# Four plain up blocks in place of six in layer 1, with VectorE's order at the change of kinds altered, and two slabs moved in layer 0's attention

## The chip, the cores and the metric

The kernel runs on one core of one Trainium2 chip. The metric is device time in microseconds (us), the median of several runs. Inputs and outputs are float32.

## What is computed

Two layers of a transformer trunk over 512 tokens of 1024 features. Layer 0 has attention within a sliding window (16 heads, with sinks), layer 1 a differential attention (8 heads). Each is followed by the same feed-forward part:

```python
D_MODEL, SEQ, D_FF, CONV_W = 1024, 512, 2816, 3

def conv_ffn(h, w_up, conv_w, conv_b, w_down):
    a, gate = jnp.split(h @ w_up, 2, axis=-1)
    a = lax.conv_general_dilated(a, conv_w[:, None, :], window_strides=(1,), padding=[(CONV_W - 1, 0)],
                                 dimension_numbers=('NWC', 'WIO', 'NWC'), feature_group_count=D_FF) + conv_b
    return (jax.nn.silu(a) * gate) @ w_down

def reference(...):
    for i in range(2):
        x = x + attention_i(rms_norm(x, attn_norm[i]))
        x = x + conv_ffn(rms_norm(x, ffn_norm[i]), ffn_w_up[i], ffn_conv_w[i], ffn_conv_b[i], ffn_w_down[i])
    return rms_norm(x, final_norm)
```

## The kernel before, in words

**Products.** Each float32 operand is split into a high part (`_hi`, a copy that ScalarE rounds) and a low part (`_lo`, the rest, which VectorE works out). `hi_lo` makes three matrix products of them on TensorE: low by high, high by low, high by high (L775 to L777). So before TensorE can use a weight or an activation, ScalarE must have made its high part and then VectorE its low part.

**The up product.** The 2816 columns of each half of `w_up` are cut into 22 blocks of 128. A block gives 128 rows of the convolution's input `a` and 128 of the gate, for 512 tokens. There are two kinds:
- A *plain* block (`up_pair` on TensorE) is 48 products of 128 x 512: 2 halves x 8 chunks of features x 3. It works on `h`, the stream times its gain but without the normalisation. That factor, `rstd`, comes later, and `gate` on VectorE multiplies it in.
- A *fast* block (`seven_products`) makes the same from seven products of quarters in place of eight (Winograd's form of Strassen's product), 7 x 4 x 3 = 84 products of 128 x 256. It needs seven operands made from the *normalised* activations: B11, B21, B22 and the sums T1 to T4. It also needs sums of weight columns, which GpSimd's DMA queue prepares in DRAM (`sum_step`), and a fourth sum that GpSimd adds up block by block (`fourth_sum`, L740 and L745), from which ScalarE and VectorE make `s_hi` and `s_lo` (`fourth_high`, `fourth_low`).

`PLAIN = (6, 6)` says how many plain blocks each layer has ahead of its fast ones. They cover the time in which VectorE makes the operands: `normed_h` (eight operations that write the normalised activations into `hn`), `t_source` (four, the sources of T1, T3, T2, T4) and `op_low` (seven low parts, after ScalarE's `op_high`).

**The order** on every engine is the order of the code, written out by hand. Each engine waits on semaphores. `gate(l, s, f)` stands for block f and is six operations on VectorE; its last one needs the SiLU of ScalarE. `low_w(up, s, f)` makes the low part of block f's weights, `seven_low` that of a fast block's, in two halves. SyncE loads the weights of block f into the buffer of block f - 2 as soon as the low part of that one is made (`load`, `load_seven`). TensorE's waits at the change of kinds are these:

```python
            def seven_products(l, s, f):
                pe.wait_ge(wlo_done, nth(l, f) * 2 - 1)
                ...
                product(l, f, at, 0, *part(1), "B11")
                product(l, f, at + 1, 0, *part(2), "B21")
                pe.wait_ge(wlo_done, nth(l, f) * 2)
                product(l, f, at, 1, *part(4), "T3").then_inc(first_bank, 1)
                ...
                pe.wait_ge(s4lo_done, nth(l, f))
                product(l, f, at + 3, 0, s4_hi[:, :], s4_lo[:, :], "B22").then_inc(products_done, 1)
```

The first fast block's `fourth_low` waits for the last plain block's gate (`u_done`).

**Layer 0's attention** goes over 4 units (`u`) of heads and 4 tiles of tokens (`t`). TensorE fills the time between a unit's small steps (`scores_a`, `probs_a`, `values_a`, `fill_qk`) with *slabs* of the next projections, later of the output projection (`out_ahead`, one slab is three products of 128 x 512); `run(slabs, k)` runs k of them. `values_a(u, t)` waits for the low part of the tile's probabilities and for VectorE to have taken the tile before out of the same bank (`olo_done`, `ot_lo` at L2266). `unit_a_before_last` is unit 2.

## Time and profile before

| | |
|---|---|
| median of 3 runs | 1104.6 us (1104.48 to 1105.83) |
| the profiled execution | 1105.43 us |
| its span | 1103.6 us |
| TensorE (PE) busy | 1092.1 us, 99% |
| VectorE (DVE) busy | 858.6 us, 78% |
| ScalarE (ACT) busy | 573.5 us, 52% |
| GpSimd (POOL) busy | 154.9 us, 14% |

The span is the time between the first and the last instruction in the trace. A matmul's row lasts until its result is written, so that matmuls in a row overlap; what one costs TensorE is the distance from its start to the start of the next. The same holds to a smaller degree for VectorE, where one operation's end may overlap the next one's start by some 0.08 us.

### The profile page before, as it was taken

Reading aid. Unit: us, or ns where it says so; the run is one execution under the profiler, and the core shown is the slowest. Engines: PE = TensorE matmul, PEld = TensorE weight load, DVE = VectorE, ACT = ScalarE, POOL = GpSimd, SP = SyncE. Lnnn points to the kernel's source line nnn. Section 1 sums busy time; section 2 is a strip of 40 time slices with the busy share of each in tenths; the row PEclk is TensorE's granted clock in tenths of the full one; section 3 lists DMA queues with packets and bytes.
Section 4 is the critical chain, followed back from the end, with each engine's and each line's share of the span. In section 5 each row is a group of like instructions: output and inputs, shape, how many; then the busy total and the mean of one; then the engine's idle time right before and its main releaser. Section 6 shows DMA issues by size and latency. Waiting matters only on the chain.

```text
span 1103.6 us, 18360 instructions
## 1 busy us (share of the span) xinstructions
PE 1092.1 (99%) x6696; PEld 992.6 (90%) x6696; DVE 858.6 (78%) x1406; ACT 573.5 (52%) x1096; POOL 154.9 (14%) x148
## 2 busy tenths in 40 slices
PE   8999999999999999999999999999999999999997
PEld 8999888899999988888999999788889999998886
DVE  6898868999999953337787888848999999975335
ACT  6888644355545433335666676645344554443334
POOL 1111110133233100001111110000133333200000
PEclk9999999999999999999999999999999999999999
DMA  6767598434444222228878681033334444333322
GB/s 199 184 170 174 124 221 199 119 109 142 118 124 143 86 96 95 95 95 224 190 197 170 174 170 60 1 114 102 100 96 144 143 137 118 101 96 98 101 101 96
DMA packets 170986, 144.08 MB, mean 131 GB/s; under 512 B 13657, under 2 KB 155190, under 8 KB 170934
## 3 DMA queue, kind: packets, MB, share of 16 engines
q1 hardware_dynamic: 161694, 109.84, 33.1%
q0 software_dynamic: 9216, 33.56, 15.4%
q8 instruction: 31, 0.51, 0.2%
q14 instruction: 21, 0.17, 0.0%
q10 hardware_dynamic: 24, 0.01, 0.0%
HBM read 141.29 MB, written 35.65 MB: 160 GB/s over the span
## 4 chain that ended last, share of the span: by engine, by line
PE 92%; DVE 4%; ACT 2%; issue 1%; DMA 1%; SPq 1%; DVEq 0%; ACTq 0%
PE ps L775 23%; PE ps L777 23%; PE ps L776 23%; PE ps L851 15%; PE ps L892 2%; PE ps L1074 2%; PE ps L1093 1%; PE ps L953 1%; DMA raw<-in_a_w_in 1%; ACT w_hi L1440 1%; DVE w_lo L2025 0%; DVE h_lo L2057 0%; DVE xT L2389 0%; DVE x_tok L2751 0%; DVE ssacc L2050 0%
## 5 line engine op out<-in xcount | busy, mean ns | idle before, releaser
L777 PE MATMUL ps<-h_hi,w_hi 128*128 128x256 f32 (+1 forms) x704 | 219.8, 312 | 0.0
L775 PE MATMUL ps<-h_hi,w_lo 128*128 128x256 f32 (+1 forms) x704 | 219.7, 312 | 0.0
L776 PE MATMUL ps<-h_lo,w_hi 128*128 128x256 f32 (+1 forms) x704 | 219.7, 312 | 0.0
L2025 DVE TENSOR_TENSOR w_lo<-raw,w_hi 128x512 fp32r<-128x512 f32 (+2 forms) x172 | 150.6, 901 | 11.5 <-ACT w_hi L1440 11.4
L1440 ACT ACTIVATE w_hi<-raw 128x512 fp32r<-128x512 f32 (+2 forms) x172 | 130.7, 792 | 34.4 <-PE ps L777 28.1
L776 PEld LDWEIGHTS ps<-h_lo,w_hi 128*128 128x128 f32 x704 | 134.4, 191 | 7.6
L775 PEld LDWEIGHTS ps<-h_hi,w_lo 128*128 128x128 f32 x704 | 134.4, 191 | 7.5
L777 PEld LDWEIGHTS ps<-h_hi,w_hi 128*128 128x128 f32 x704 | 134.4, 191 | 7.4
L851 PE MATMUL ps<-w_hi,h_lo 128*128 128x384 f32 x368 | 126.1, 343 | 0.5 <-DVE w_lo L2025 0.4
L2421 DVE TENSOR_TENSOR u_lo<-u_all,u_hi 128x512 fp32r<-128x512 f32 x44 | 30.4, 691 | 123.4 <-ACT u_hi L1732 123.4
L2486 DVE TENSOR_TENSOR w_lo<-raw,w_hi 128x1536 fp32r<-128x1536 f32 x64 | 125.9, 1973 | 0.0
L851 PE MATMUL ps<-w_hi,h_hi 128*128 128x384 f32 x368 | 125.8, 342 | 0.0
L851 PE MATMUL ps<-w_lo,h_hi 128*128 128x384 f32 x368 | 125.5, 341 | 0.0
L775 PE MATMUL ps<-u_hi,w_lo 128*128 128x512 f32 (+1 forms) x304 | 104.9, 345 | 0.1
L776 PE MATMUL ps<-u_lo,w_hi 128*128 128x512 f32 (+1 forms) x304 | 104.8, 345 | 0.0
L777 PE MATMUL ps<-u_hi,w_hi 128*128 128x512 f32 (+1 forms) x304 | 104.7, 345 | 0.0
L1732 ACT ACTIVATE u_hi<-u_all 128x512 fp32r (+1 forms) x44 | 27.6, 631 | 142.1 <-PE ps L777 142.1
L740 POOL TENSOR_TENSOR raw<-raw 128x512 f32<-128x512 f32 x32 | 61.8, 1932 | 274.5 <-DMA raw<-w_sums 274.5
L851 PEld LDWEIGHTS ps<-w_hi,h_lo 128*128 128x128 f32 x368 | 69.2, 188 | 5.1 <-DVE v_lo L2080 2.9
L851 PEld LDWEIGHTS ps<-w_hi,h_hi 128*128 128x128 f32 x368 | 69.3, 188 | 0.8
L851 PEld LDWEIGHTS ps<-w_lo,h_hi 128*128 128x128 f32 x368 | 69.2, 188 | 0.3
L775 PE MATMUL ps<-w_hi,u_lo 128*128 128x512 f32 x176 | 68.6, 390 | 0.0
(252 smaller groups left out, 2501.6 us busy)
## 6 DMA issues: line engine op xcount, KB each, us to landing
w_sums<-in_ffn_w_up POOLq DMA_DIRECT2D x64, 512.0 KB, 7.0
raw<-in_ffn_w_up SPq DMA_DIRECT2D x56, 512.0 KB, 4.8
raw<-in_ffn_w_down SPq DMA_DIRECT2D x44, 512.0 KB, 3.2
raw<-w_sums SPq DMA_DIRECT2D x32, 512.0 KB, 5.7
raw<-in_b_w_in SPq DMA_DIRECT2D x24, 512.0 KB, 6.7
raw<-in_ffn_w_up SPq DMA_DIRECT2D x32, 256.0 KB, 3.0
raw<-in_a_w_in SPq DMA_DIRECT2D x3, 1024.0 KB, 7.3
raw<-in_a_w_out SPq DMA_DIRECT2D x2, 1536.0 KB, 11.6
```

What stands on the lines that cost most here:

```text
L740: pool.tensor_tensor(raw[:, s, 5 * QC:6 * QC], raw[:, s, 3 * QC:4 * QC], raw[:, s, QC:2 * QC], ALU.add)\
L775: pe.matmul(out_, a_lo, b_hi, start=start, stop=False)
L776: pe.matmul(out_, a_hi, b_lo, start=False, stop=False)
L777: return pe.matmul(out_, a_hi, b_hi, start=False, stop=stop)
L851: ins = pe.matmul(ps[:, pj(u, t), 0:UW], a[:, kc, tok], b[:, kc, :], start=(kc == kc0 and m == 0), stop=(kc == kc1 and m == 2))
L892: ins = pe.transpose(ps[:, bank, c * P:(c + 1) * P], i, ident[:, :])
L1074: ins = pe.matmul(ps[:, s_bank(t) + e, 0:n], a[rows, 0, q], b[rows, 1, 0:n], start=(m == 0), stop=(m == 2))
L1440: act.activation(w_hi[:, s, at], raw[:, s, at], ACT.Copy).then_inc(hi_done, 1)
L1732: act.activation(u_hi[:, s, :], u_all[:, bass.ds(f, 1), :], ACT.Copy).then_inc(uhi_done, 1)
L2025: dve.tensor_tensor(w_lo[:, s, at], raw[:, s, at], w_hi[:, s, at].bitcast(F32), ALU.subtract).then_inc(lo_done, 1)
L2421: dve.tensor_tensor(u_lo[:, s, :], u_all[:, bass.ds(f, 1), :].rearrange("p a b -> p (a b)"), u_hi[:, s, :].bitcast(F32), ALU.subtract).the ...
L2486: dve.tensor_tensor(w_lo[:, s, at], raw[:, s, at], w_hi[:, s, at].bitcast(F32), ALU.subtract)\
```

## The change

In layer 1 four up blocks are plain and eighteen fast, in place of six and sixteen. From the gate of block 0 on, VectorE's operations stand in another order: all eight `normed_h` after the first gate, then the second gate, all the B operands and all four sources of T, and only then the third gate. T4's low part stands ahead of the last plain gate and not inside it. ScalarE's order follows. In layer 0's attention, unit 2, TensorE runs one slab ahead of `values_a(u, 1)` that ran behind it, and one ahead of `values_a(u, 2)` that ran behind it.

```diff
-PLAIN = (6, 6)
+PLAIN = (6, 4)
@@ TensorE, unit_a_before_last
-                run(slabs, 5)
+                run(slabs, 6)
                 values_a(u, 1)
-                run(slabs, 1)
                 scores_a(u, 3)
                 probs_a(u, 2)
                 fill_qk("A", u + 1, 0)
                 fill_qk("A", u + 1, 1)
                 run(slabs, 2)
                 fill_qk("A", u + 1, 2)
+                run(slabs, 1)
                 values_a(u, 2)
-                run(slabs, 2)
+                run(slabs, 1)
                 probs_a(u, 3)
@@ ScalarE, feed_forward
-                op_high(l, "B11")
+                if p > 4:
+                    op_high(l, "B11")
                 block(p - 4, 0)
+                if p == 4:
+                    block(p - 3, 1)
+                    op_high(l, "B11")
                 op_high(l, "B21")
                 op_high(l, "B22")
-                block(p - 3, 1)
+                if p > 4:
+                    block(p - 3, 1)
                 seven_high(l, 0, p)
@@ VectorE, feed_forward
                 if p > 4:
                     gate(l, 0, p - 6)
                     low_w(up, 0, p - 4)
-                normed_h(l, range(HK))
-                if p > 4:
+                    normed_h(l, range(HK))
                     gate(l, 1, p - 5)
                     low_w(up, 1, p - 3)
-                normed_h(l, range(HK, KC))
-                op_low(l, "B11")
+                    normed_h(l, range(HK, KC))
+                    op_low(l, "B11")
                 gate(l, 0, p - 4)
                 low_w(up, 0, p - 2)
+                if p == 4:
+                    normed_h(l, range(KC))
+                    gate(l, 1, p - 3)
+                    low_w(up, 1, p - 1)
+                    op_low(l, "B11")
                 op_low(l, "B21")
                 op_low(l, "B22")
                 t_source(l, 0, "T1", "B12", "B11")
-                gate(l, 1, p - 3)
-                low_w(up, 1, p - 1)
+                if p > 4:
+                    gate(l, 1, p - 3)
+                    low_w(up, 1, p - 1)
                 t_source(l, 1, "T3", "B22", "B12")
...
                 op_low(l, "T1")
-                gate(l, 1, p - 1, lambda: op_low(l, "T4"))
+                if p == 4:
+                    op_low(l, "T4")
+                gate(l, 1, p - 1, (lambda: op_low(l, "T4")) if p > 4 else None)
                 fourth_low(l, p)
```

In the rows of the order below, `w_lo` of 2048 columns is `low_w`, `u_all<-xT` is `normed_h`, the six operations from `normed<-ps,rstd` to `u_all<-gated,normed` are a gate, `u_lo`, `b_ops` and `h_lo` of 1024 columns are the low parts of operands, and `u_all<-u_all` is a source of T. On VectorE, layer 1, from the low part of block 2's weights on, there stood before:

```order
L2025 TENSOR_TENSOR w_lo<-raw,w_hi 128x2048
L2454 SCALAR_TENSOR_TENSOR u_all<-xT,vecs,rstd 128x512 x4
L2430 TENSOR_TENSOR normed<-ps,rstd 128x512
L2431 TENSOR_SCALAR conv<-normed,vecs 128x512
L2432 SCALAR_TENSOR_TENSOR conv<-normed,vecs,conv 128x511
L2434 SCALAR_TENSOR_TENSOR conv<-normed,vecs,conv 128x510
L2439 TENSOR_TENSOR normed<-ps,rstd 128x512
L2441 TENSOR_TENSOR u_all<-gated,normed 128x512
L2025 TENSOR_TENSOR w_lo<-raw,w_hi 128x2048
L2454 SCALAR_TENSOR_TENSOR u_all<-xT,vecs,rstd 128x512 x4
L2475 SCALAR_TENSOR_TENSOR u_lo<-u_all,u_hi 128x1024
L2430 TENSOR_TENSOR normed<-ps,rstd 128x512
```

and there stands now:

```order
L2030 TENSOR_TENSOR w_lo<-raw,w_hi 128x2048
L2459 SCALAR_TENSOR_TENSOR u_all<-xT,vecs,rstd 128x512 x8
L2435 TENSOR_TENSOR normed<-ps,rstd 128x512
L2436 TENSOR_SCALAR conv<-normed,vecs 128x512
L2437 SCALAR_TENSOR_TENSOR conv<-normed,vecs,conv 128x511
L2439 SCALAR_TENSOR_TENSOR conv<-normed,vecs,conv 128x510
L2444 TENSOR_TENSOR normed<-ps,rstd 128x512
L2446 TENSOR_TENSOR u_all<-gated,normed 128x512
L2030 TENSOR_TENSOR w_lo<-raw,w_hi 128x2048
L2480 SCALAR_TENSOR_TENSOR u_lo<-u_all,u_hi 128x1024
L2480 SCALAR_TENSOR_TENSOR b_ops<-u_all,b_ops 128x1024 x2
L2469 TENSOR_TENSOR u_all<-u_all 128x4x256 x4
```

The second half of `normed_h` has moved ahead of the second gate, and where the third gate stood, behind the first operand's low part, all the other B operands and the four sources now come first.

Further on in VectorE's order, at the first fast weights (`w_lo` of 1536 columns, two halves) and the last plain block's gate, there stood before:

```order
L2486 TENSOR_TENSOR w_lo<-raw,w_hi 128x1536 x2
L2475 SCALAR_TENSOR_TENSOR h_lo<-u_all,h_hi 128x1024 x3
L2430 TENSOR_TENSOR normed<-ps,rstd 128x512
L2431 TENSOR_SCALAR conv<-normed,vecs 128x512
L2432 SCALAR_TENSOR_TENSOR conv<-normed,vecs,conv 128x511
L2434 SCALAR_TENSOR_TENSOR conv<-normed,vecs,conv 128x510
L2475 SCALAR_TENSOR_TENSOR h_lo<-u_all,h_hi 128x1024
L2439 TENSOR_TENSOR normed<-ps,rstd 128x512
L2441 TENSOR_TENSOR u_all<-gated,normed 128x512
L2493 TENSOR_TENSOR s_lo<-s_raw,s_hi 128x512
```

and there stands now:

```order
L2491 TENSOR_TENSOR w_lo<-raw,w_hi 128x1536 x2
L2480 SCALAR_TENSOR_TENSOR h_lo<-u_all,h_hi 128x1024 x4
L2435 TENSOR_TENSOR normed<-ps,rstd 128x512
L2436 TENSOR_SCALAR conv<-normed,vecs 128x512
L2437 SCALAR_TENSOR_TENSOR conv<-normed,vecs,conv 128x511
L2439 SCALAR_TENSOR_TENSOR conv<-normed,vecs,conv 128x510
L2444 TENSOR_TENSOR normed<-ps,rstd 128x512
L2446 TENSOR_TENSOR u_all<-gated,normed 128x512
L2498 TENSOR_TENSOR s_lo<-s_raw,s_hi 128x512
```

T4's low part has moved out of the gate to the three before it; `s_lo`, which is `fourth_low`, stays behind the gate.

On TensorE, in unit 2 of layer 0's attention, `ot_hi` with `w_lo` begins a slab, and `pt_hi` with `pt_lo` begins the products of `values_a(u, 1)`; the piece of the difference is

```order
 L776 MATMUL ps<-ot_lo,w_hi 128x512
 L777 MATMUL ps<-ot_hi,w_hi 128x512
+L775 MATMUL ps<-ot_hi,w_lo 128x512
+L776 MATMUL ps<-ot_lo,w_hi 128x512
+L777 MATMUL ps<-ot_hi,w_hi 128x512
 L775 MATMUL ps<-pt_hi,pt_lo 128x256
 L776 MATMUL ps<-pt_lo,pt_hi 128x256
```

with the same slab gone from its place behind the values; the piece at `values_a(u, 2)` reads alike.

## Rows read from the trace of the kernel before

**Rows 1.** The page: span, busy time, granted clock of TensorE in 40 slices.

```profile
span 1103.6 us, 18360 instructions
...
PE 1092.1 (99%) x6696; PEld 992.6 (90%) x6696; DVE 858.6 (78%) x1406; ACT 573.5 (52%) x1096; POOL 154.9 (14%) x148
...
PEclk9999999999999999999999999999999999999999
```

**Rows 2.** TensorE's timeline, layer 1: start, duration, operation.

```profile
792.50 0.39 PE L775 MATMUL ps<-h_hi,w_lo 128*128 128x512 f32 x1
...
814.26 0.28 PE L775 MATMUL ps<-u_hi,w_lo 128*128 128x256 f32 x1
...
823.04 0.39 PE L775 MATMUL ps<-b_ops,s_lo 128*128 128x256 f32 x1
...
824.70 0.39 PE L775 MATMUL ps<-u_hi,w_lo 128*128 128x256 f32 x1
...
976.00 0.71 PE L1352 MATMUL ps<-ident,xT 128*128 128x128 f32 x5
```

**Rows 3.** VectorE's timeline, same columns, in brackets idle time before it.

```profile
762.08 0.69 DVE L2430 TENSOR_TENSOR normed<-ps,rstd 128x512 f32<-128x512 f32 x1 [2.54 <-ACT rstd L1475]
...
768.70 2.73 DVE L2454 SCALAR_TENSOR_TENSOR u_all<-xT,vecs,rstd 128x512 f32<-128x512 f32 x4
771.35 0.69 DVE L2430 TENSOR_TENSOR normed<-ps,rstd 128x512 f32<-128x512 f32 x1
...
781.63 1.23 DVE L2475 SCALAR_TENSOR_TENSOR u_lo<-u_all,u_hi 128x1024 fp32r<-128x1024 f32 x1 [1.12 <-ACT u_hi L1749]
782.78 0.68 DVE L2430 TENSOR_TENSOR normed<-ps,rstd 128x512 f32<-128x512 f32 x1
...
786.99 2.29 DVE L2025 TENSOR_TENSOR w_lo<-raw,w_hi 128x2048 fp32r<-128x2048 f32 x1
789.19 2.36 DVE L2475 SCALAR_TENSOR_TENSOR b_ops<-u_all,b_ops 128x1024 fp32r<-128x1024 f32 x2
...
792.73 0.68 DVE L2430 TENSOR_TENSOR normed<-ps,rstd 128x512 f32<-128x512 f32 x1
...
799.14 5.81 DVE L2464 TENSOR_TENSOR u_all<-u_all 128x1024 f32<-128x1024 f32 x3
804.87 0.68 DVE L2430 TENSOR_TENSOR normed<-ps,rstd 128x512 f32<-128x512 f32 x1
...
810.14 3.42 DVE L2486 TENSOR_TENSOR w_lo<-raw,w_hi 128x1536 fp32r<-128x1536 f32 x2
813.48 3.49 DVE L2475 SCALAR_TENSOR_TENSOR h_lo<-u_all,h_hi 128x1024 fp32r<-128x1024 f32 x3
816.88 0.68 DVE L2430 TENSOR_TENSOR normed<-ps,rstd 128x512 f32<-128x512 f32 x1
...
822.29 0.69 DVE L2493 TENSOR_TENSOR s_lo<-s_raw,s_hi 128x512 fp32r<-128x512 f32 x1
```

**Rows 4.** GpSimd's timeline, layer 1.

```profile
797.22 3.15 POOL L740 TENSOR_TENSOR raw<-raw 128x512 f32<-128x512 f32 x1 [142.29 <-DMA raw<-w_sums]
...
806.92 1.29 POOL L740 TENSOR_TENSOR raw<-raw 128x512 f32<-128x512 f32 x1 [4.32 <-DMA raw<-w_sums]
```

**Rows 5.** VectorE's timeline in layer 0, the same three sources.

```profile
216.03 3.73 DVE L2464 TENSOR_TENSOR u_all<-u_all 128x1024 f32<-128x1024 f32 x3
```

**Rows 6.** TensorE's timeline, layer 0's attention.

```profile
106.36 0.35 PE L775 MATMUL ps<-pt_hi,pt_lo 128*128 128x256 f32 x1 [0.33 <-issue]
...
122.24 0.47 PE L775 MATMUL ps<-ot_hi,w_lo 128*128 128x512 f32 x1
```

**Rows 7.** Windows: stretch, length, busy us of PE, PEld, DVE, ACT, POOL.

```profile
105.00:122.00 17.00, 16.07 (x98) 13.51 (x97) 16.14 (x40) 12.85 (x45) 2.74 (x4) 1.00 0.66 126
```

**Rows 8.** VectorE's timeline, layer 0's attention.

```profile
121.23 0.87 DVE L2266 TENSOR_TENSOR ot_lo<-ps,ot_hi 64x256 fp32r<-64x256 f32 x2
```

## The prediction

> **What bounds the kernel now.** I read the page first. TensorE's granted clock is at its upper level, 2.4 GHz, in every slice, and VectorE is busy for 858.6 of 1103.6 us [rows 1]. That says little of the change of kinds, so I went to the timeline of TensorE there. Plain blocks 4 and 5 fill 792.50 to 814.26, 21.76 us for two, so 10.88 us for one. The first fast block starts at 814.26, its seventh product at 823.04, the second fast block at 824.70, and the sixteenth has ended by 976.00: (976.00 - 824.70) / 15 = 10.09 us for one [rows 2]. TensorE loses nearly nothing there. It is the bound, and whatever delays the start of the fast blocks delays the end.
>
> The third view is VectorE's timeline of the same stretch. The reader is to see two things in it. VectorE starts on block 0 only at 762.08, when the normalisation is known, and from there it has one idle piece of 1.12 us. And the two halves of the first fast weights' low parts start at 810.14, so that both are there at about 813.5, 0.8 us before TensorE wants them [rows 3]. Six plain blocks were just enough for VectorE to make the seven operand pairs. The question is what four do.
>
> **What the blocks give.** Two blocks change from 10.88 to 10.09 us: 2 x 0.79 = 1.6 us less TensorE time [rows 2]. That is all the change can win there: 0.14% of the run, less than the 0.2% (about 2.2 us) at which a measurement of this kernel can tell a difference.
>
> **What VectorE still has to do before the first fast block.** It starts at 762.08 as before, since blocks 0 and 1 keep their time. In the new order, with durations from start to start [rows 3]:
> - gate of block 0, with its short wait, and low part of block 2's weights: 768.70 - 762.08 = 6.62
> - eight `normed_h`: twice 771.35 - 768.70, so 5.30
> - gate of block 1: as 786.99 - 782.78, 4.21
> - low part of block 3's weights: 789.19 - 786.99, 2.20
> - low part of B11: 782.78 - 781.63, 1.15; of B21 and B22 with the source of T1: 792.73 - 789.19, 3.54
> - the sources of T3, T2 and T4: 3.65, from layer 0, where they run undisturbed in one row of 3.73 us [rows 5], less the 0.08 by which such rows overlap the next
> - gate of block 2: 4.21
> - the first half of block 4's low weights: half of 813.48 - 810.14, 1.67
>
> The sum is 32.55, so 794.6 at the earliest. GpSimd comes on top. Its sum of the fourth operand for the first fast block ran from 797.22, 7.9 us after VectorE was through with the weights two blocks before (786.99 + 2.29 = 789.28) [rows 3, 4]. Beside it the same three sources took 804.87 - 799.14 = 5.73 us and not 3.65: 2.08 us for GpSimd's pair of operations. The next one, at 806.92, lengthened a gate from 4.21 to 810.14 - 804.87 = 5.27: 1.06 us [rows 3, 4]. Both come before the first fast block in the new order too, at about 776.7 and 790, since SyncE's loads hang on the same two low parts. I charge 3.14 us, which gives 797.8.
>
> The Trainium skill (SBUF: State Buffer, Who interferes with whom) says that a VectorE operation with two SBUF inputs and a GpSimd operation that reads SBUF exclude each other, and that the later one stands still until the other is through. By that rule three GpSimd operations of 1.29 us would cost up to 3.9 in place of 3.1 us, and the forecast below would be 0.7 us higher; the rows' smaller price is the one used.
>
> **First wait.** Block 3 ends where block 4 started before, at 792.50. TensorE starts block 4 at about 797.9, 5.4 us late. Part of that, 0.9 us, can show one block earlier: block 3's low weights are ready at 762.08 + 6.62 + 5.30 + 4.21 + 2.20 + 2.08 + about 0.1 = 782.6, and TensorE wants them at 792.50 - 10.88 = 781.6. The sum is the same.
>
> **Second wait.** The seventh product comes 823.04 - 814.26 = 8.78 us after a fast block's start, so TensorE is there at 806.7. It needs `fourth_low`, which stands behind the last plain block's gate. VectorE: second half of the weights 1.67 (799.4), the low parts of T3, T2, T1 816.88 - 813.48 = 3.40 (802.8), of T4 a third of that, 1.13 (804.0), then from the gate's start to `fourth_low` 822.29 - 816.88 less the T4 that stood in between before, 4.28 (808.3), and 0.69 for itself: 808.9 [rows 3]. TensorE goes on at 809.0, 2.3 us late. The T operands themselves are ready just before they are wanted (T3 at 800.6, wanted 2.9 us after 797.9). That T4 now stands ahead of the gate costs nothing new: before, it stood inside it. ScalarE's T operands are no limit, since it has been waiting for VectorE's sources, and their sum lies 5 us earlier than VectorE wants them.
>
> **Sum.** From the seventh product to the second fast block 824.70 - 823.04 = 1.66: block 5 starts at 810.7. Before, 824.70 was followed by 15 blocks, now 810.7 by 17. The end moves by 810.7 + 2 x 10.09 - 824.70 = +6.1 us. The same from the parts: -1.6 + 5.4 + 2.3 = 6.1. What follows keeps its relations, since VectorE stands at the same operation relative to TensorE when block 5 starts as it did for block 7.
>
> **The sums of weight columns** that GpSimd's queue makes in layer 1's attention grow from 16 to 18 blocks of columns, an eighth more. GpSimd had been idle 142.29 us, all of it a wait for block 6's data, when it began on that block [rows 4]; an eighth of the time that the sums took is far less: nothing.
>
> **Layer 0's two slabs.** At 106.36 TensorE had been idle 0.33 us ahead of `values_a`, and a slab now fills that [rows 6]. Earlier scores, transposes and the second moved slab follow. But VectorE is busy 16.14 of the 17.00 us from 105 to 122 [rows 7], its small operations leaving only the gaps between dependent steps, and its last low part there ends at 121.23 + 0.87 = 122.10 [rows 8]. TensorE's next slab takes it up at 122.24 [rows 6], as many slabs having run before it in either order. What TensorE wins earlier it waits there. I take 0; the bounds are a gain of 0.9 (that 0.33 and a like wait ahead of the next values) and a loss of 0.4 (a slab is three products of 10.88 / 48 = 0.23, so 0.7, less the 0.33 that was idle), should the values be late for someone.
>
> The profiled execution took 1105.43 us beside its span of 1103.6. The sum against it is 1111.5. The median of the runs is 1104.6, 0.8 lower, and so is the forecast: **1110.7 us**.
>
> **Rivals.**
> 1. VectorE has enough room after all, and only the 1.6 us for two blocks is left: 1103.0 us, on the other side. For it speaks that VectorE had 0.8 us in hand and an idle 1.12 before, and that two gates and two weights, 2 x 6.41 = 12.8 us, leave its list. Against it: 21.8 us leave TensorE's. It decides if both fast weight halves and the fourth part come in time, so if the first half is ready by 792.5; even without GpSimd the list says 794.6. To be faster at all, the two waits together would have to stay under 1.6 us. Chance 0.06. A case between, waits of 1 to 3.5 us in all, gives 1104 to 1106.5: 0.04.
> 2. GpSimd costs VectorE little in its new place, because its operations fall on other ones, or because the loads come later. Then VectorE is through with everything 3.1 us sooner and the time is 1110.7 - 3.1 = 1107.6. For it: the price of the pair was paid by the sources of T, and in the new order the weights' low parts and gates stand beside it. Against it: the single operation of 806.92 did lengthen a gate, by 1.06 [rows 3, 4]. Half of the price is as likely as none; 1107 to 1109.5 has chance 0.15.
> 3. TensorE's clock falls in the wait. The granted clock shows no fall anywhere [rows 1], but no wait of 5 us either. At 1.2 GHz a product would take twice its 8.78 / 6 = 1.46 us. The first 2.3 us lost so are hidden, since the seventh product waits for VectorE anyhow; all six products slow would lose 8.8 and add 6.5: 1117 us. Chance of more than 1 us added: 0.08. The Trainium skill (TensorE: Matmul & The Clock Gate, Part 1) says that the clock drops to half after a long enough idle stretch of TensorE and comes back only with sustained work. By that rule some of block 4 would run slow, which is why this case is here; the price above is worked out from rows.
>
> **How the numbers follow.** The list of VectorE as reckoned has 0.67, rival 2 0.15, rival 3 0.08, rival 1 0.06, the case between 0.04. The range runs from rival 2's end without GpSimd, 1107.3, to the locks charged in full with a little clock, 1112.7. Faster by over 0.2%: 0.06. Within 0.2%: 0.04. Slower by over 0.2%: 0.90.
>
> **What the changed profile would show.** In VectorE's timeline no idle piece between the first gate and the first fast weights. TensorE idle ahead of the first fast block for 4 to 5.5 us, released by the low part of the fast weights, and again ahead of its seventh product for about 2.3 us, released by the fourth's low part. TensorE's plain block 10.9, its fast block 10.1 us. GpSimd's first pair near 777, beside a VectorE operation that is 1 to 2 us too long. In layer 0 no wait ahead of the second values, and one as late as before at the slab near 122. The prediction is wrong if VectorE is through with the first half before 793, or if later fast blocks take up the delay.

## The result, and the profile after

| | median | runs |
|---|---|---|
| before | 1105.03 us (1104.48 to 1105.83) | 4 |
| changed | 1111.71 us (1110.68 to 1112.22) | 4 |

The ratio is 1.0061, with a 95% interval from 1.0049 to 1.0073. The changed kernel is slower by 6.7 us; 6.1 were forecast. Its profiled execution took 1112.17 us beside a span of 1110.4, the one before 1105.43 beside 1103.6.

The page hardly shows it. Span, busy time and granted clock answer to [rows 1]:

```profile
span 1110.4 us, 18569 instructions
...
PE 1092.6 (98%) x6768; PEld 996.8 (90%) x6768; DVE 865.6 (78%) x1414; ACT 578.5 (52%) x1104; POOL 154.7 (14%) x152
...
PEclk9999999999999999999999999999999999999999
```

TensorE is busy as long as before in a span that is 6.8 us longer. The waits say where it stood; of TensorE's, grouped by what ended them (us in total, times, longest), these three lie at layer 1's change of kinds, 5.6 us together:

```profile
PE ps L775 <- DVE w_lo L2491: 4.1, 1, 4.1
...
PE ps L775 <- DVE s_lo L2498: 0.8, 1, 0.8
PE ps L775 <- DVE w_lo L2030: 0.7, 1, 0.7
```

TensorE's timeline there answers to [rows 2] (idle time before a row in brackets):

```profile
749.06 0.39 PE L775 MATMUL ps<-h_hi,w_lo 128*128 128x512 f32 x1
...
783.10 0.50 PE L775 MATMUL ps<-h_hi,w_lo 128*128 128x512 f32 x1 [0.70 <-DVE w_lo L2030]
...
798.40 0.58 PE L775 MATMUL ps<-u_hi,w_lo 128*128 128x256 f32 x1 [4.13 <-DVE w_lo L2491]
...
809.62 0.39 PE L775 MATMUL ps<-b_ops,s_lo 128*128 128x256 f32 x1 [0.82 <-DVE s_lo L2498]
...
811.29 0.39 PE L775 MATMUL ps<-u_hi,w_lo 128*128 128x256 f32 x1
...
982.75 1.91 PE L1352 MATMUL ps<-ident,xT 128*128 128x128 f32 x16
```

749.06 is the first product of block 0. In the trace before, that row stood at 748.44, with two rows of layer 0 that come up below:

```profile
105.18 0.39 PE L775 MATMUL ps<-ot_hi,w_lo 128*128 128x512 f32 x1
...
112.59 0.35 PE L775 MATMUL ps<-pt_hi,pt_lo 128*128 128x256 f32 x1 [0.60 <-DVE ot_lo L2266]
...
748.44 0.39 PE L775 MATMUL ps<-h_hi,w_lo 128*128 128x512 f32 x1
```

So 0.62 us had been lost ahead of layer 1's up product. From block 0 to the second fast block, block 5, it took 811.29 - 749.06 = 62.23 us. I call this distance **the way**; it is free of what happened earlier in an execution, and it is what the experiments are read by. The forecast has it at 810.7 - 748.44 = 62.3. From there to the first row of L1352, the transposes that open layer 1's down product, it is 171.46 us for 17 blocks, 10.09 each as before.

VectorE's timeline, answering to [rows 3]:

```profile
762.70 0.69 DVE L2435 TENSOR_TENSOR normed<-ps,rstd 128x512 f32<-128x512 f32 x1 [2.53 <-ACT rstd L1475]
...
775.93 1.76 DVE L2437 SCALAR_TENSOR_TENSOR conv<-normed,vecs,conv 128x511 f32<-128x511 f32 x1
777.72 1.67 DVE L2439 SCALAR_TENSOR_TENSOR conv<-normed,vecs,conv 128x510 f32<-128x510 f32 x1
...
780.76 2.28 DVE L2030 TENSOR_TENSOR w_lo<-raw,w_hi 128x2048 fp32r<-128x2048 f32 x1
...
786.49 5.98 DVE L2469 TENSOR_TENSOR u_all<-u_all 128x1024 f32<-128x1024 f32 x4
...
796.59 3.42 DVE L2491 TENSOR_TENSOR w_lo<-raw,w_hi 128x1536 fp32r<-128x1536 f32 x2
...
808.88 0.69 DVE L2498 TENSOR_TENSOR s_lo<-s_raw,s_hi 128x512 fp32r<-128x512 f32 x1
```

and GpSimd's, answering to [rows 4]:

```profile
775.84 1.29 POOL L740 TENSOR_TENSOR raw<-raw 128x512 f32<-128x512 f32 x1 [135.79 <-DMA raw<-w_sums]
777.21 1.62 POOL L745 TENSOR_TENSOR s_raw<-raw 128x512 f32<-128x512 f32 x1
...
789.46 1.93 POOL L740 TENSOR_TENSOR raw<-raw 128x512 f32<-128x512 f32 x1 [10.62 <-DMA raw<-w_sums]
```

The reader is to see that the low parts of the fast weights begin at 796.59, 33.89 us after the first gate, and that the two operations of the gate that stand beside GpSimd's pair took 1.76 and 1.67 us instead of 0.75. Between them VectorE idles only 0.24 us, for the first gate's SiLU. That is the list of the prediction, 32.55 + 3.14 less the half of 1.67 us: 34.0.

Last, what the prediction left to a rival. Windows of TensorE behind the first wait (stretch, its length, busy us with the number of products, granted clock, DMA share, GB/s):

```profile
798.00:800.00 2.00, 1.60 (x7) 0.60 0.00 0
800.00:802.00 2.00, 2.00 (x12) 0.54 0.25 74
802.00:804.00 2.00, 2.00 (x19) 1.00 1.08 321
```

The granted clock fell to its lower level, 1.2 GHz, for some 3 us, and came back to 2.4 GHz. The page's slices of 28 us hide it.

### The profile page after: what moved, and what is told of

It is laid out like the page before. It is cut to its first block, busy times and chain, and to the rows that moved or that the text cites. A ratio compares the mean times of both kernels' runs of the same rounds, so it can differ in the third digit from the quotient of the medians.

```text
span 1110.4 us, 18569 instructions
## 1 busy us (share of the span) xinstructions
PE 1092.6 (98%) x6768; PEld 996.8 (90%) x6768; DVE 865.6 (78%) x1414; ACT 578.5 (52%) x1104; POOL 154.7 (14%) x152
## 4 chain that ended last, share of the span: by engine, by line
PE 91%; DVE 6%; ACT 1%; issue 1%; DMA 0%; SPq 0%; DVEq 0%
PE ps L775 23%; PE ps L777 22%; PE ps L776 22%; PE ps L851 16%; PE ps L892 2%; PE ps L1074 2%; PE ps L1093 1%; PE ps L953 1%; DVE w_lo L2030 1%; DVE u_all L2469 1%; ACT w_hi L1440 1%; DVE u_all L2459 0%; DVE h_lo L2062 0%; DVE h_lo L2480 0%; DVE xT L2394 0%
## 5 line engine op out<-in xcount | busy, mean ns | idle before, releaser
L775 PE MATMUL ps<-h_hi,w_lo 128*128 128x256 f32 (+1 forms) x704 | 216.4, 307 | 0.7 <-DVE w_lo L2030 0.7
L776 PE MATMUL ps<-h_lo,w_hi 128*128 128x256 f32 (+1 forms) x704 | 216.3, 307 | 0.0
L777 PE MATMUL ps<-h_hi,w_hi 128*128 128x256 f32 (+1 forms) x704 | 216.3, 307 | 0.0
L2030 DVE TENSOR_TENSOR w_lo<-raw,w_hi 128x512 fp32r<-128x512 f32 (+2 forms) x170 | 146.1, 885 | 10.6 <-ACT w_hi L1440 10.5
L1440 ACT ACTIVATE w_hi<-raw 128x512 fp32r<-128x512 f32 (+2 forms) x170 | 126.8, 779 | 28.2 <-PE ps L777 23.4
L2491 DVE TENSOR_TENSOR w_lo<-raw,w_hi 128x1536 fp32r<-128x1536 f32 x68 | 135.1, 1992 | 0.0
L775 PE MATMUL ps<-u_hi,w_lo 128*128 128x512 f32 (+1 forms) x312 | 108.0, 346 | 4.2 <-DVE w_lo L2491 4.1
L776 PE MATMUL ps<-u_lo,w_hi 128*128 128x512 f32 (+1 forms) x312 | 107.5, 345 | 0.0
L777 PE MATMUL ps<-u_hi,w_hi 128*128 128x512 f32 (+1 forms) x312 | 107.5, 345 | 0.0
L775 PEld LDWEIGHTS ps<-u_hi,w_lo 128*128 128x128 f32 x312 | 59.6, 191 | 12.3 <-DVE w_lo L2491 4.9
```

What stands on the lines that cost most here:

```text
L775: pe.matmul(out_, a_lo, b_hi, start=start, stop=False)
L776: pe.matmul(out_, a_hi, b_lo, start=False, stop=False)
L777: return pe.matmul(out_, a_hi, b_hi, start=False, stop=stop)
L1440: act.activation(w_hi[:, s, at], raw[:, s, at], ACT.Copy).then_inc(hi_done, 1)
L2030: dve.tensor_tensor(w_lo[:, s, at], raw[:, s, at], w_hi[:, s, at].bitcast(F32), ALU.subtract).then_inc(lo_done, 1)
L2491: dve.tensor_tensor(w_lo[:, s, at], raw[:, s, at], w_hi[:, s, at].bitcast(F32), ALU.subtract)\
```

## The experiments

All ways and ratios beside each other; each ratio is to the kernel before, timed on the same chip.

| kernel | ratio (95%) | the way, us |
|---|---|---|
| changed | 1.0061 (1.0049 to 1.0073) | 62.23 |
| changed, slabs back | 1.0055 (1.0042 to 1.0069) | 61.47 |
| changed, TensorE kept busy | 1.0062 (1.0048 to 1.0075) | 61.47 |
| changed, fast weights ahead of gate 2 | 1.0064 (1.0050 to 1.0078) | 61.74 |
| before, with four plain blocks only | 1.0067 (1.0053 to 1.0081) | 62.31 |
| changed, GpSimd short | 1.0032 (1.0020 to 1.0044) | 59.32 |
| changed, gates short | 1.0013 (1.0004 to 1.0022) | 57.09 |
| changed, both short | 0.9990 (0.9981 to 0.9999) | 54.62 |
| before, both slabs moved | 0.9999 (0.9990 to 1.0008) | |
| before, first slab moved | 1.0008 (0.9999 to 1.0017) | |
| before, eight plain blocks | 1.0012 (1.0003 to 1.0021) | |

The way is read as in the changed kernel's timeline above, from the first product of block 0 to the first of the second fast block; with the slabs back, as 810.39 - 748.92.

### Is the loss in layer 1? The slabs put back, and alone

The changed kernel with layer 0's order of before (the second kernel is the reverse, the kernel before with the new order of slabs):

```diff
-                run(slabs, 6)
+                run(slabs, 5)
                 values_a(u, 1)
+                run(slabs, 1)
...
-                run(slabs, 1)
                 values_a(u, 2)
-                run(slabs, 1)
+                run(slabs, 2)
```

> The changed kernel with layer 0's two slabs back in their old places; layer 1's four plain blocks and new orders stay. My theory: the second moved slab is the first of the output columns 4, whose bank is free only when VectorE has made the low part of the second queries (112.91 us in the changed kernel's trace), so it waits 1.28 us and holds up the values behind it; at the slab near 122 us that has cost 0.45 us against where unit 2 began. So this kernel should pass that slab 0.4 to 0.5 us sooner than the changed one (counted from the first slab near 105 us), and end about 0.5 us sooner: 6.1 to 6.3 us over the kernel before, ratio 1.0056. Rival A, the delay there is an accident of one execution: no difference to the changed kernel, ratio 1.006. Rival B, the slabs carry much of the loss: ratio under 1.004.

> The kernel before with the two slabs moved alone, six plain blocks in layer 1. My theory: slower by 0.4 to 0.5 us (ratio 1.0004), with an idle piece of 1.2 to 1.3 us ahead of the second moved slab and none at the change of kinds. Rival A (what the prediction took): no difference at the slab near 122 us, since VectorE ends its low part there at the same time. Rival B, the slabs carry much of the loss: slower by 3 us or more.

With the slabs back it took 1111.27 us, ratio 1.0055; with the slabs alone 1105.19 us, ratio 0.9999. The loss stays with the first and is absent from the second: it belongs to layer 1. But the stretch in layer 0 did grow. In the changed kernel, TensorE from the first slab of the stretch to the one that stood at 122.24 in [rows 6]:

```profile
104.88 0.39 PE L775 MATMUL ps<-ot_hi,w_lo 128*128 128x512 f32 x1
...
106.27 0.28 PE L775 MATMUL ps<-pt_hi,pt_lo 128*128 128x256 f32 x1
...
108.80 1.09 PE L892 MATMUL ps<-ident,qk 128*128 128x128 f32 x8 [0.50 <-DVE qk L2079]
...
113.02 0.47 PE L775 MATMUL ps<-ot_hi,w_lo 128*128 128x512 f32 x1 [1.28 <-issue]
...
113.79 0.28 PE L775 MATMUL ps<-pt_hi,pt_lo 128*128 128x256 f32 x1
...
122.41 0.47 PE L775 MATMUL ps<-ot_hi,w_lo 128*128 128x512 f32 x1
```

That is 17.53 us, against 122.24 - 105.18 = 17.06 before, 17.05 with the slabs back and 17.50 with the slabs alone. The first moved slab did what was said: 106.27 has no idle time ahead, and 0.50 us of it is waited for at `qk` instead. The second one waits itself, 1.28 us. The profile names no cause ("issue"), the code does: it is the first slab of an output column block whose bank is free only when VectorE has made the low part of the second filling of q (`bank_free` waits for `tlo_done`). That is this row of VectorE:

```profile
112.22 0.69 DVE L2101 TENSOR_TENSOR qt_lo<-ps,qt_hi 128x512 fp32r<-128x512 f32 x1
```

It ends at 112.91, and the slab starts at 113.02. In the six other traces with both slabs the slab starts 0.10 us behind that end too. So the slab's wait of 1.28 us took the place of the 0.60 us that the values had waited at 112.59, and the values came 113.79 - 104.88 = 8.91 us after the first slab instead of 7.41. All but 0.47 us of this was made up by 122.41.

### Which of the two slabs?

The kernel before, with the first slab moved alone:

```diff
-                run(slabs, 5)
+                run(slabs, 6)
                 values_a(u, 1)
-                run(slabs, 1)
```

> The kernel before with only the first of the two moved slabs ahead of the values (the sixth of the first output block's row, instead of behind values_a(2,1)); the second stays where it was. Nothing is left out. Theory: the first moved slab alone costs nothing and gives nothing: it fills the 0.33 us in which TensorE waited at 106.36, and at the filling of q and k, 2.4 us later, TensorE waits 0.5 us for VectorE's qk again, as it does in the changed kernel. The distance from the first slab of that row to the one that stood at 122.24 in the kernel before stays at 17.06 us within 0.1, since the 0.45 us that it grew in every kernel with both slabs (17.53, 17.50, 17.47, 17.49) belong to the second one, which waits 1.28 to 1.30 us for its bank. The total is that of the kernel before, 1104.9 us within 0.6, ratio 1.0000. Rival (the first slab is what delays the values and all behind them): the distance is 17.3 us or more with the second slab back in its place.

It took 1105.43 us, ratio 1.0008. The trace, from the first slab to the one near 122:

```profile
104.31 0.39 PE L775 MATMUL ps<-ot_hi,w_lo 128*128 128x512 f32 x1
...
121.39 0.47 PE L775 MATMUL ps<-ot_hi,w_lo 128*128 128x512 f32 x1
```

17.08 us: the 0.45 us is gone with the second slab back in its place. The totals can't tell so little; the verdict rests on the traces.

### What do two blocks cost, without a wait?

```diff
-PLAIN = (6, 6)
+PLAIN = (6, 8)
```

> The kernel before with one number changed: eight plain blocks in layer 1 in place of six, nothing else. It measures the price of the two kinds of block by itself, without a wait at the change of kinds: VectorE has more time ahead of the change, not less. Theory: two blocks cost 10.88 us instead of 10.08 to 10.09, +1.6 us, ratio 1.0014 (1106.6 us). Rival (the change of kinds at block 6 already costs something in the kernel before, which more plain blocks would take away): less than +1.6 us; its first fast block took 10.4 us instead of 10.08, so at most 0.3 of that is to be had, +1.3 us.

1105.95 us, ratio 1.0012 (1.0003 to 1.0021), +1.3 us, where 1.6 was the first guess and 1.3 the rival's. The trace explains the difference. TensorE, the first and the second fast block:

```profile
835.34 0.28 PE L775 MATMUL ps<-u_hi,w_lo 128*128 128x256 f32 x1
...
845.41 0.28 PE L775 MATMUL ps<-u_hi,w_lo 128*128 128x256 f32 x1
```

Eight plain blocks took 835.34 - 747.77 = 87.57 us, 10.9 each, and the first fast one 10.07 instead of 824.70 - 814.26 = 10.44 in [rows 2]. More cover gives back 0.4 us at the change of kinds. So the 1.6 us of two blocks is real, and is the whole stake.

### What is VectorE's part of the loss?

The changed kernel with layer 1's four plain gates without their two shifted taps, which now run in layer 0 alone (behind `else`):

```diff
+                first = dve.tensor_scalar(c, a, w(R_CONVW + 2 * FB), w(R_CONVB), ALU.mult, ALU.add)
+                if l:
+                    first.then_inc(conv_done, 1)
+                else:
+                    own.link(first)
...
```

> The changed kernel with the two shifted taps of the convolution left out in layer 1's four plain gates (1.57 us of VectorE each, so 4.7 us less ahead of the first fast weights and 6.3 less ahead of the fourth's low part). My theory, VectorE's list sets both waits, whatever is in it: TensorE's idle time ahead of the first fast block falls from 4.1 us to under 0.7 and the second fast block starts 6 to 6.3 us sooner, so the time is 1105.5 to 1106, ratio 1.0005 (with the two slabs' 0.5). Rival, loads, the sums' DMA or ScalarE's T operands are the limit: the waits stay above 3 us, ratio above 1.004.

1106.51 us, ratio 1.0013: 5 us of the loss go with 6 us of VectorE's work. More was expected, at most 1106 us and a first wait under 0.7. Its timeline and TensorE's:

```profile
766.84 0.69 DVE L2450 TENSOR_TENSOR u_all<-gated,normed 128x512 f32<-128x512 f32 x1 [1.81 <-ACT gated L1736]
```

```profile
795.17 0.39 PE L775 MATMUL ps<-u_hi,w_lo 128*128 128x256 f32 x1 [1.56 <-DVE w_lo L2495]
...
804.81 0.39 PE L775 MATMUL ps<-b_ops,s_lo 128*128 128x256 f32 x1 [0.75 <-DVE s_lo L2502]
```

The way shrank by 5.1 us, where four gates shorter by 1.57 would give 6.3. The first of these rows has the reason: the first gate now waited 1.81 us for ScalarE's SiLU, against 0.24 in the changed kernel, so that its saving of 1.57 was lost. GpSimd, which the next section takes up, cost VectorE 2.5 us here and 2.9 in the changed kernel, which gave back 0.4.

### What is GpSimd's part?

The changed kernel with GpSimd's three operations ahead of the first fast block cut to 16 columns or to a memset, which leaves out part of the result:

```diff
+                n = 16 if l and is_block(f, PLAIN[l], PLAIN[l] + 1) else QC
...
+                if l and is_block(f, PLAIN[l]):
+                    pool.memset(s4_raw[:, :], 0.0).then_inc(s4_done, 1)
+                    return
```

> The changed kernel in which GpSimd's three operations ahead of layer 1's first fast block are made small or take nothing from SBUF: the first sum of blocks 4 and 5 covers 16 of 512 columns, and the second of block 4 is a memset in place of a sum (that part of the result is left out). My theory: VectorE's list loses the 3.1 us that these operations cost it, the second fast block starts 3.1 us sooner, 1108.5 us, ratio 1.0032. Rival A, GpSimd costs VectorE nothing in the new place: no change, ratio 1.006. Rival B, by full exclusion of the later one: up to 3.9 us sooner, ratio 1.0025.

1108.68 us, ratio 1.0032, the way 2.9 us shorter. One of the two operations of the gate that GpSimd had stretched, and the four sources:

```profile
775.17 0.75 DVE L2441 SCALAR_TENSOR_TENSOR conv<-normed,vecs,conv 128x511 f32<-128x511 f32 x1
...
783.80 5.00 DVE L2473 TENSOR_TENSOR u_all<-u_all 128x1024 f32<-128x1024 f32 x4
```

The gate took 4.21 us for 6.14, and the sources 5.00 for 5.98: 1.93 + 0.98 = 2.9 us was GpSimd's price in the changed kernel. That is the 3.1 us of the theory within 0.2, and less than the 3.9 us by which each of the three operations would hold up VectorE for its whole length. And the price is not fixed. The same code with the slabs back, VectorE and GpSimd:

```profile
775.79 0.75 DVE L2437 SCALAR_TENSOR_TENSOR conv<-normed,vecs,conv 128x511 f32<-128x511 f32 x1
```

```profile
775.87 1.81 POOL L740 TENSOR_TENSOR raw<-raw 128x512 f32<-128x512 f32 x1 [135.77 <-DMA raw<-w_sums]
```

Here VectorE's operation began 0.08 us ahead of GpSimd's, kept its 0.75 us, and GpSimd's took 1.81 us. In the changed kernel GpSimd's began 0.09 us ahead, took 1.29, and VectorE's 1.76. The gate took 5.39 us in the one and 6.14 in the other, and this 0.75 us is the whole difference between the ways 61.47 and 62.23. The Trainium skill (SBUF — State Buffer, Who interferes with whom) says that the order of issue, and not the shape of the operation, decides which of the two engines blocks; the traces agree in this pair, with 1.76 and 1.81 us for whichever came second.

### Does the fall of the clock cost anything?

The changed kernel with sixty small products in TensorE's first wait:

```diff
+                if l and is_block(f, PLAIN[l]):
+                    for _ in range(60):
+                        pe.matmul(ps[:, 7, 0:P], ones_r[:, :], ones_r[:, :], start=True, stop=True)
```

> The changed kernel, with 60 further products of a 128 x 128 block of ones on TensorE between the last product of layer 1's fourth plain block and the first product of its first fast block. They write a bank that nothing reads and fill the idle time of 4.13 us in which TensorE waits for VectorE's w_lo; nothing of the result changes. In the changed kernel the granted clock falls to 0.54 to 0.60 behind that wait, and the six products ahead of the one that wants s_lo take 10.2 us instead of 8.7. Theory (the second wait hides it: VectorE brings s_lo at one time, whatever the clock): the clock stays at 1.00, the six products take 8.7 us, the wait ahead of s_lo grows from 0.8 to 2.3 us, and the time stays at 1111.7 us within 1 us (ratio to the kernel before 1.006). Rival (the clock's fall is paid for): the products behind s_lo come earlier too, and up to 1.5 us are gained, 1110.2 us, ratio 1.0047. What could spoil it: 60 such products at 0.06 us are 3.6 us; if each takes 0.1 us they outlast the wait by some 2 us, which would show as no idle time at all ahead of the first fast product and a second wait of less than 2.3 us.

1111.41 us, ratio 1.0062, the same as the changed kernel. The clock stayed up:

```profile
798.00:800.00 2.00, 2.00 (x20) 1.00 0.10 28
```

```profile
799.22 0.33 PE L775 MATMUL ps<-u_hi,w_lo 128*128 128x256 f32 x1
...
808.07 0.39 PE L775 MATMUL ps<-b_ops,s_lo 128*128 128x256 f32 x1
```

```profile
807.32 0.69 DVE L2501 TENSOR_TENSOR s_lo<-s_raw,s_hi 128x512 fp32r<-128x512 f32 x1
```

The sixty products took 0.11 us each, 6.65 in all, so they outlasted the wait, and the seventh product found VectorE just ready: `s_lo` ended at 808.01. The six products in front of it took 8.85 us instead of 809.62 - 798.40 = 11.22 less the 0.82 of waiting. The way is 61.47 us, that of the kernel with the slabs back, whose clock did fall and whose GpSimd price is the same (1.66 and 0.94 for 0.75 and 0.69). So the 1.5 us that the slow products lose lie wholly within the wait for `s_lo`.

### Does the order on VectorE matter?

It was tried twice. First the changed kernel with the gate of block 2 behind the fast weights' halves:

```diff
-                gate(l, 0, p - 2)
+                if p > 4:
+                    gate(l, 0, p - 2)
                 seven_low(l, 0, p, 0)
                 seven_low(l, 0, p, 1)
+                if p == 4:
+                    gate(l, 0, p - 2)
```

> The changed kernel with one edit: VectorE's gate for block 2 (4.2 us, from 792.39 in the changed kernel) is put behind the two lower halves of the first fast block's weights instead of ahead of them. Nothing is left out. The work on VectorE up to s_lo is the same. Theory (the sum of VectorE's work up to s_lo decides, the order inside it does not): w_lo is done 4.2 us earlier, the first wait of TensorE goes from 4.13 us to about 0, the clock does not fall, and the wait ahead of s_lo grows from 0.8 to some 6 to 6.5 us (4.1 moved and 1.4 of clock that is no longer lost), so that s_lo comes at the same time and the total stays at 1111.7 us within 1 us, ratio 1.006; if the clock falls in the later and longer wait instead, what follows it is not hidden by anything, and up to 1.5 us are added (1113.2). Rival (the place of the first wait decides, and the second wait would stay at 0.8 us): 4 us faster than the changed kernel, 1107.6 us, ratio 1.0024. A further risk: block 2's gated product comes later by the 1.1 to 2.2 us of the weights' halves, which could hold up ScalarE or the projection of that block; that would be seen as an idle row of TensorE at another place.

1111.63 us, ratio 1.0064. The first fast block starts without a wait, and then:

```profile
799.84 0.47 PE L775 MATMUL ps<-h_hi,w_lo 128*128 128x256 f32 x1 [4.26 <-DVE h_lo L2480]
```

The same 4 us is waited for at the third product, for T3, and 0.85 us ahead of `s_lo` as before. The total of the expectation held, its place didn't: I had put all of it ahead of `s_lo`, and forgot that T3 stands behind the moved gate as well. The clock fell behind this wait too, to 0.50 in the window from 800 to 802 and 0.66 in the next, and as TensorE still waited for `s_lo`, that cost nothing either; the expectation had feared up to 1.5 us. The way of 61.74 is 0.27 longer than that of the kernel with the slabs back, at the same GpSimd price; 0.18 of it is a wait of VectorE for ScalarE's high part of T3.

Then the old order with four plain blocks, so the kernel before with `PLAIN = (6, 4)` and nothing else:

> The kernel before with one number changed: four plain blocks in layer 1 in place of six. VectorE's and ScalarE's order at the change of kinds is that of the kernel before (the eight halves of normed_h and the lower half of B11 come ahead of the gate of block 0, and T3 and T1 are made behind the gate of block 1), and the slabs stay where they were. Nothing is left out. VectorE does the same work between the first gate and the first fast weights, in another order, from the same start. Theory (the sum of VectorE's work decides, the order does not): s_lo comes when it came in the changed kernel, and the time is that of the changed kernel with its slabs back, 1111.3 us within 0.6, ratio 1.006. In the trace the wait moves: the lower weights of block 2 come some 6.6 us later than in the changed kernel, so TensorE waits 4 to 5.5 us at block 2 and only 1 to 2.5 us at the first fast block; the clock may fall at block 2, in whose room it is not paid for. The way from block 0 to the second fast block stays at 62.2 us within 0.8. Rival (the altered order is worth something): the two waits add up, block 3 begins so late that the first fast block is held by TensorE and not by VectorE, and the kernel is 1 us or more slower than the changed one: 1112.7 us or more, ratio 1.007 or more.

1112.01 us, ratio 1.0067, the way 62.31 us. TensorE waits once, at block 2:

```profile
775.47 0.79 PE L775 MATMUL ps<-h_hi,w_lo 128*128 128x512 f32 x1 [5.39 <-DVE w_lo L2025]
```

and VectorE waits for ScalarE's high part of B11, which the altered order avoids:

```profile
767.77 1.23 DVE L2475 SCALAR_TENSOR_TENSOR u_lo<-u_all,u_hi 128x1024 fp32r<-128x1024 f32 x1 [1.13 <-ACT u_hi L1749]
```

The wait moved by two blocks and the sum stayed, but for a little. At equal GpSimd price (2.2 us here and with the slabs back, whose way was 61.47) the altered order is worth 0.84 us in the trace, a little under that 1.13, which the totals, 1.0067 and 1.0055 with wide intervals, can't confirm. What was expected as a second wait of 1 to 2.5 us didn't come. In its place the clock fell behind the 5.39 us, and ten products of block 2 were 0.43 us apart instead of 0.23, 2.0 us in all; TensorE then ran on without a wait and was at its seventh product at 808.2, just as `s_lo` was there:

```profile
807.51 0.69 DVE L2493 TENSOR_TENSOR s_lo<-s_raw,s_hi 128x512 fp32r<-128x512 f32 x1
```

So the old order stood at the edge: a little more lost to the clock would have been paid for.

### Is anything else in the way?

The changed kernel with short gates and short GpSimd operations together:

> The changed kernel with both savings that were tried apart: the gates of layer 1's plain blocks are left without their two shifted taps (VectorE, 4 x 1.5 us), and GpSimd's three operations ahead of the first fast block are made small. Part of the result is left out by both. Apart they shortened the way from layer 1's first block to its second fast block from 62.23 us to 57.09 and to 59.32 us. Theory (work of VectorE and what GpSimd adds to it is all that stands between the changed kernel and the gain of four plain blocks): the two savings add up until both waits are gone, and the way goes down to what TensorE needs, 44.5 us to the first fast block without a wait and 10.1 to 10.4 for that block, 54.6 to 54.9 us; the time is 1111.7 - 7.4 = 1104.3 us with the bounds 1103.8 and 1105.3, ratio 0.9994, a gain over the kernel before of at most 1.2 us since the moved slabs and layer 0's own change of kinds still cost what they cost. Rival (a third thing would hold the first fast block, such as ScalarE's SiLU or the loads): the way stays above 56 us and the kernel is slower than before, 1105.8 us or more.

1103.70 us, ratio 0.9990 (0.9981 to 0.9999). TensorE, first products of block 0, of block 4 and of block 5:

```profile
748.14 0.39 PE L779 MATMUL ps<-h_hi,w_lo 128*128 128x512 f32 x1
...
792.19 0.28 PE L779 MATMUL ps<-u_hi,w_lo 128*128 128x256 f32 x1
...
802.76 0.39 PE L779 MATMUL ps<-u_hi,w_lo 128*128 128x256 f32 x1
```

The profile shows no wait any more, the way is 54.62 us, and only now do the two fast blocks pay: the total, a tenth under the lower bound of the expectation, is 1.0 us under the 1104.65 of the kernel before beside it. VectorE is still at the edge: the first fast block took 10.57 us, against 10.07 with eight plain blocks, and its seventh product began 0.06 us behind the end of `s_lo`. The changed kernel's way of 62.23 puts its end 6.13 us later than before, relative to block 0, so four plain blocks win only if the way is under 62.23 - 6.13 = 56.1 us. VectorE would need some 6 us less to do ahead of `s_lo`. By that the 54.62 us should win 1.5, less the 0.5 of the slabs. No version with the whole computation got there, and none tried was faster than the kernel before.

## Why the prediction was right, and where it missed

- **The bound and the blocks.** Right: TensorE is the bound at the change of kinds, 10.9 and 10.09 us for a block after as before, and nothing behind block 5 takes up the delay. The price of two blocks by itself, +1.3 us when two more were made plain, agrees with 1.6 less what the longer cover gives back.
- **VectorE's list, 32.55 us and 3.14 for GpSimd.** Right as a sum: to the start of the fast weights 33.89 us against 34.0. In it the GpSimd price was 2.9 where 3.14 was charged. Four other kernels paid 2.2 (slabs back, TensorE kept busy, weights ahead of the gate, old order) and one 2.5: in the four a third of what rival 2 hoped for came true (3.14 - 2.2 = 0.9 of its 3.1 us). So that the way came out at 62.23 beside 62.3 is in part luck of which operation began first; with the same code there it was 61.47 in two other traces.
- **First wait 5.4 us, of which 0.9 could show one block earlier.** Measured 4.13 and 0.70, which is less than 5.4 together, but the starts are right: once the 0.62 us lost earlier are taken off, block 3 began at 782.48 (forecast 782.6) and block 4 at 797.78 (797.9). A row's idle time counts from the end of the row before, and that lies 0.16 us behind the usual start of the next (rows of 0.39 us, 0.23 apart), so each wait delays by that much more than it shows.
- **Second wait 2.3 us.** The size missed: 0.82 was measured. The seventh product started 809.62 - 0.62 = 809.0, as forecast, since `s_lo` sets it; but TensorE was at it later, as its six products before took 10.4 us and not 8.78. The term that was off is TensorE's arrival, reckoned at the upper clock.
- **Rival 3, the clock falls.** It happened, for a part of the six products: some 1.5 us were lost, all of it inside the 2.3 us that the rival's own text called hidden. The kept-up clock of the experiment gave nothing back.
- **Sum +6.1 in layer 1.** Measured 982.75 - 976.00 = 6.75 at the end, less 0.62 at block 0: 6.13.
- **Layer 0's slabs, forecast 0.** This step missed, by 0.47 us in the trace, a shade over its bound of 0.4. The prediction asked what VectorE's list holds back, and never what the moved slab itself waits for. Its bank was not yet free, so it put 1.28 us ahead of the values in place of the 0.60 that it was to fill; the first slab, moved alone, cost nothing.
- **Ahead of block 0** the trace of after has 0.62 us more: 0.47 of the slabs, less 0.30 because the first slab of the stretch was reached earlier (104.88 and 105.18), and 0.45 between there and block 0. Of this last, 0.35 lies at layer 0's own change of kinds, whose code didn't change: the first two fast blocks took 10.34 and 10.17 us instead of 10.07 and 10.08. Of the ten other traces five show it (10.26 to 10.48 for the first) and four do not (10.07), one lies between (10.13), in kernels with the slabs moved and with them in place. Whether the slabs make it more likely stays open.

The total agrees better than its parts. 1110.7 was forecast and 1111.7 measured: 0.5 is the slabs, and 0.4 that the kernel before had a median of 1105.03 with its fourth run, where the forecast started from 1104.6. In the total the missed size of the second wait cancels, because VectorE and not TensorE sets the seventh product.

## What to carry to other kernels

Where a slow kind of block covers another engine's preparation, add up that engine's list from its start to the first thing wanted, and compare it with the cover that is left: two blocks fewer took 21.8 us of cover away to win 1.6, and the order of the list chose where the wait stood, and changed its sum by under 1 us. Before an operation is moved up to fill a wait, look up what it waits for itself. And compare traces over a distance inside the program, such as the way here, for it shows 0.5 us that totals of 1100 us can't; but ask first what else can differ inside it from one execution to the next.

## What the runs showed of the hardware

- **The clock after an idle piece.** With 1.56 us idle ahead of the first fast block (gates short) the granted clock stayed at 1.00 in the three windows from 793 to 800. With 2.22 us (GpSimd short) it fell:

```profile
790.00:796.00 6.00, 3.78 (x19) 0.93 0.00 0
796.00:798.00 2.00, 2.00 (x11) 0.50 0.16 46
798.00:800.00 2.00, 2.00 (x17) 0.86 1.01 299
```

  By the distances of its products, TensorE ran at full speed for the first 0.4 us behind the restart at 794.75, then with 0.21 us from product to product instead of 0.12 until 798.5. After 4.13 us idle the products were slow at once, from 798.40 to 801.8. Nearly twice as long an idle piece did not make it dearer: the six products took 10.4 us in both, about 1.5 more than with TensorE kept busy. The prediction had thought only of the long wait. The Trainium skill (TensorE: Matmul & The Clock Gate, Part 1) ties the clock to how busy TensorE has been lately; the rows agree, in that the fall follows the idle piece, and goes back once products run again. Behind the 5.39 us wait of the old order the products were 0.43 us apart instead of 0.23 until 779.7; the 2.0 us that this lost took the place of later waits, as told above.
- **GpSimd against VectorE.** A GpSimd operation of 1.29 us lengthened the VectorE operation that began just behind it by 1.01 us, and was itself lengthened to 1.81 when it began 0.08 us behind one. So the same code there had a way of 61.47 or of 62.23 us, decided by under 0.2 us of phase. A difference of up to 0.8 us between the ways of two traces therefore says nothing until GpSimd's part of it has been looked up in both.
